# The w_out product of a hybrid block with seven block products per pair of row tiles

**Trace summary.** How to read it: one execution, slowest core, us unless ns; L and a number is a source line. 1 busy time by engine, 2 the same in 40 slices (tenths; PEclk the granted TensorE clock), 3 DMA queues, 4 the chain that set the end, 5 groups by cost and what they waited for, 6 DMA issues and landing times.

```text
span 684.9 us, 11666 instructions; the slowest of 8 cores (683.1 to 684.9 us)
## 1 busy us (share of the span) xinstructions
PE 663.4 (97%) x3617; PEld 333.2 (49%) x3678; DVE 381.9 (56%) x846; ACT 290.0 (42%) x614; POOL 174.7 (26%) x263
## 2 busy tenths in 40 slices
PE   5899999999999999999999999999999999999995
PEld 2655444475455454554444444444444444444442
DVE  3674687532654636333457676684555555555556
ACT  4672343242322223222577777733433233323445
POOL 2000265130313213010365576640101010101000
PEclk9999999999999999999999999999999999999998
DMA  8891258960095831319092040055343445344503
GB/s 199 225 276 30 34 76 126 149 96 4 3 152 79 136 63 14 64 24 146 3 144 40 7 73 1 1 123 139 77 125 98 124 109 131 93 115 117 138 16 124
DMA packets 57102, 63.29 MB, mean 92 GB/s; under 512 B 33617, under 2 KB 39889, under 8 KB 57042
## 3 DMA queue, kind: packets, MB, share of 16 engines
q0 software_dynamic: 17632, 27.56, 27.3%
q1 hardware_dynamic: 39120, 34.39, 18.3%
q10 hardware_dynamic: 290, 0.59, 0.3%
HBM read 74.10 MB, written 8.39 MB: 120 GB/s over the span
## 4 chain that ended last, share of the span: by engine, by line
PE 92%; DMA 3%; DVE 2%; issue 1%; ACT 1%; DVEq 0%; SPq 0%; ACTq 0%
PE ps L388 35%; PE ps L517 16%; PE ps L418 10%; PE ps L540 8%; PE ps L489 8%; PE ps L561 7%; DMA sb_mixT<-x 3%; PE ps L454 2%; PE ps L503 1%; PE ps L476 1%; PE ps L468 1%; PE ps L369 1%; PE ps L405 1%; DVE sb_regB L998 1%; DVE sb_regA L1028 0%
## 5 line engine op out<-in xcount | busy, mean ns | idle before, releaser
L388 PE MATMUL ps<-sb_regA,sb_regB 128*128 128x512 bf16 x1126 | 259.3, 378 | 2.1 <-ACT sb_regB L759 0.3
L388 PEld LDWEIGHTS ps<-sb_regA,sb_regB 128*128 128x128 bf16 x1160 | 110.2, 97 | 123.8 <-issue 0.2
L517 PE MATMUL ps<-sb_wout,sb_mixT 128*128 128x512 bf16 x500 | 112.5, 379 | 0.6
L759 ACT ACTIVATE sb_regB<-ps 128x512 bf16<-128x512 f32 (+1 forms) x85 | 48.5, 572 | 106.3 <-PE ps L418 49.4
L517 PEld LDWEIGHTS ps<-sb_wout,sb_mixT 128*128 128x128 bf16 x512 | 50.0, 98 | 59.9
L759 ACT ACTIVATE sb_mixT<-ps 128x512 bf16<-128x512 f32 x64 | 38.2, 597 | 85.4 <-PE ps L388 85.4
L1376 POOL TENSOR_TENSOR sb_mixT<-sb_mixT,sb_regB 128x512 bf16<-128x512 bf16 x32 | 37.0, 1156 | 140.7 <-DVE sb_regB L1081 136.1
L418 PE MATMUL ps<-sb_regA,sb_regB 128*128 128x410 bf16 x400 | 70.2, 336 | 0.0
L1074 DVE SCALAR_TENSOR_TENSOR sb_regB<-sb_regB,sb_convw 128x512 bf16<-128x512 bf16 x56 | 59.1, 1056 | 6.2 <-DVE sb_regB L1070 0.5
L540 PE MATMUL ps<-sb_regB,sb_regA 128*128 128x512 bf16 x252 | 57.7, 379 | 0.2
L561 PE MATMUL ps<-sb_regB 128*128 128x512 bf16 x243 | 55.9, 379 | 1.2 <-DVE sb_regA L1168 0.9
(11 more groups left out here) (136 smaller groups left out, 710.7 us busy)
## 6 DMA issues: line engine op xcount, KB each, us to landing
sb_regB<-w_in POOLq DMA_DIRECT2D x48, 256.0 KB, 7.0
sb_mixT<-x SPq DMA_DIRECT2D x16, 512.0 KB, 7.2
sb_regA<-x SPq DMA_DIRECT2D x16, 512.0 KB, 4.1
out<-sb_regA SPq DMA_DIRECT2D x14, 512.0 KB, 2.6
sb_wout<-w_kv POOLq DMA_DIRECT2D x4, 1024.0 KB, 13.3
sb_wout<-w_out POOLq DMA_DIRECT2D x4, 1024.0 KB, 11.9
sb_wout<-w_qt POOLq DMA_DIRECT2D x1, 2048.0 KB, 19.5
sb_wout<-w_xo POOLq DMA_DIRECT2D x1, 2048.0 KB, 19.8
```

Source lines behind the costliest of these rows:

```text
L388: ins = e.matmul(out=ps[:, :], lhsT=wblk[:, slot, k, :], rhs=hT[:, k, 2 + tg * 512:2 + (tg + 1) * 512], start=(k == 0), stop=(k == 7))
L517: ins = e.matmul(out=psf[S1B[cg]][:, :], lhsT=mixT[:, jc, t * 128:(t + 1) * 128], rhs=wout[:, jc, cg * 512:(cg + 1) * 512], start=(n == 0) ...
L759: e.activation(out=out, in_=psf[n % 3][:, 0:width], func=func).then_inc(s_of[g[0]], 1)
```

**Timings so far.**

- time, median of 3 runs: 686.84 us (686.15 to 819.66)
- span of the profiled execution, slowest of 8 cores: 684.9 us (cores 683.1 to 684.9)
- TensorE matmul busy: 663.4 us, 97%
- VectorE busy: 381.9 us, 56%
- ScalarE busy: 290.0 us, 42%
- GpSimd busy: 174.7 us, 26%
- granted TensorE clock, mean: 0.997 to 0.998 on all cores

**Reference program.**

```python
h = rms_norm(x, norm_mix_g)
x = x + mixer_sublayer(h, ...)     # ends in concatenate([a, bo]) (2048 wide) @ w_out (2048 x 1024)
h = rms_norm(x, norm_x_g)
m = rms_norm(mem, norm_mem_g)
x = x + memory_cross_attention(h, m, w_q, w_kv, w_xo)   # 4 heads, 256 memory rows
return rms_norm(x, norm_final_g)
```

**Change tried.** Row tiles 0, 1, 2 and 15 keep the plain product. Tiles 3 to 14 go in six pairs (a, b). For a pair, the left matrix is 2 x 2 blocks (tile a or b, first or second half of the 2048 channels) and w_out is 2 x 2 blocks (half of the channels, half of the 1024 columns). Seven products of blocks, eight matmuls each, take the place of eight. The sums of blocks that they need are made by VectorE: three differences of w_out blocks once (GpSimd makes a fourth, `t3`), and four sums of left blocks per pair, one of them written over the left block of tile b. The first product is in bank 6; ScalarE copies it to bank 7, onto which TensorE adds the later products, with two more copies by ScalarE to memory (`E5`, `U2`) that GpSimd adds to x. The x tiles have six buffers in place of four.

```diff
+        def pe_product(e, bank, lhs, rhs, first):
+            for k in range(8):
+                ins = e.matmul(out=psf[bank][:, :], lhsT=lhs[:, k, :], rhs=rhs(k), start=(first and k == 0),
+                               stop=(k == 7), skip_group_check=True)
+            ins.then_inc(s_pr, 1)
...
         def pe_attention(e):
...
-            for n in range(2, NT - 1):
-                pe_s1(e, n, 0)
-                pe_s1(e, n, 1)
-                pe_scores(e, n - 1, 0)
-                pe_scores(e, n - 1, 1)
-                if n < NT - 2:
-                    pe_out(e, n - 2, 0)
-                    pe_out(e, n - 2, 1)
...
+            for q in range(NPAIR):
+                a, b = pair(q)
+                pe_p1(e, q)
+                pe_p5(e, q)
+                pe_p6(e, q)
+                pe_scores(e, a - 1, 0)
+                pe_scores(e, a - 1, 1)
+                pe_p2(e, q)
+                pe_p3(e, q)
+                pe_p7(e, q)
+                pe_out(e, a - 2, 0)
+                pe_out(e, a - 2, 1)
+                pe_p4(e, q)
+                if q < NPAIR - 1:
+                    pe_out(e, a - 1, 0)
+                    pe_out(e, a - 1, 1)
+                pe_scores(e, a, 0)
+                pe_scores(e, a, 1)
...
+        def pe_p6(e, q):
+            a, b = pair(q)
+            if q == 0:
+                e.wait_ge(s_t, 4)
+            e.wait_ge(s_e1, q + 1)
+            e.wait_ge(s_lf, 4 * q + 3)
+            pe_product(e, BBANK, sums(q)[1], lambda k: T2[:, k, :], False)
...
+        def act_e1(e, q):
+            a, b = pair(q)
+            e.wait_ge(s_pr, 7 * q + 1)
+            e.wait_ge(s_xa1, 2 * a)
+            e.activation(out=psf[BBANK][:, :], in_=psf[ABANK][:, :], func=AF.Copy).then_inc(s_e1, 1)
...
         def act_attention(e):
...
+            for q in range(NPAIR):
+                a, b = pair(q)
+                act_e1(e, q)
+                act_e5(e, q)
+                act_u2(e, q)
+                if q == 0:
+                    act_sqb(e, 0)
+                act_exp(e, a - 1)
+                act_sqa(e, a)
+                act_sqb(e, a - 2)
+                act_sqa(e, b)
+                if q < NPAIR - 1:
+                    act_sqb(e, a - 1)
+                act_exp(e, a)
...
+        def dve_t(e, no, half):
+            r = slice(4 * half, 4 * half + 4)
+            out, in0, in1 = ((T1, B12, B11), (T2, B22, T1), (T4, B21, T2))[no]
...
+            e.tensor_tensor(out=out[:, r, :], in0=in0[:, r, :], in1=in1[:, r, :], op=ALU.subtract).then_inc(s_t, 1)
...
+        def dve_left(e, q):
+            a, b = pair(q)
+            S1, S2, S4 = sums(q)
...
+            e.tensor_tensor(out=S1, in0=left(b, 0), in1=left(b, 1), op=ALU.add).then_inc(s_lf, 1)
+            e.wait_ge(s_lf, 4 * q + 1)
+            e.tensor_tensor(out=left(b, 0), in0=left(a, 0), in1=left(b, 0), op=ALU.subtract).then_inc(s_lf, 1)
+            e.tensor_tensor(out=S2, in0=S1, in1=left(a, 0), op=ALU.subtract).then_inc(s_lf, 1)
+            e.wait_ge(s_lf, 4 * q + 3)
+            e.tensor_tensor(out=S4, in0=left(a, 1), in1=S2, op=ALU.subtract).then_inc(s_lf, 1)
...
         def dve_attention(e):
...
+            for q in range(NPAIR):
+                a, b = pair(q)
+                if q >= 1:
+                    dve_fin(e, a - 3)
+                dve_share(e, a - 2)
+                dve_max(e, a - 1, 0)
+                dve_max(e, a - 1, 1)
+                dve_block(e, q, 4, ABANK, a, 0, 0)
+                dve_share(e, a - 1)
+                dve_block(e, q, 5, CBANK, a, 1, 2)
+                dve_cast(e, a)
+                dve_block(e, q, 6, BBANK, b, 1, 1)
+                if q < NPAIR - 1:
+                    dve_left(e, q + 1)
+                if q == 0:
+                    dve_fin(e, 0)
+                dve_add2(e, a - 2, 0)
+                dve_add2(e, a - 2, 1)
+                dve_block(e, q, 7, BBANK, b, 0, 0)
+                dve_cast(e, b)
+                if q < NPAIR - 1:
+                    dve_add2(e, a - 1, 0)
+                dve_fin(e, a - 2)
+                if q < NPAIR - 1:
+                    dve_add2(e, a - 1, 1)
+                dve_max(e, a, 0)
+                dve_max(e, a, 1)
...
+        def pool_pre(e, q):
+            a, b = pair(q)
...
+            e.tensor_tensor(out=x1(b)[:, 512:1024], in0=x1(b)[:, 512:1024], in1=E5, op=ALU.add).then_inc(s_px, 1)
...
+            e.tensor_tensor(out=x1(a)[:, 512:1024], in0=x1(a)[:, 512:1024], in1=U2, op=ALU.add).then_inc(s_px, 1)
```

More of the change, by code:

```diff
@@ L20 @@
 STAGE = list(range(5, 16)) + [1, 2]
-NX1 = 4
+NX1 = 6
+NREG = 3
+NPAIR = 6
 NS2 = 3
-REGB = 35200
+REGB = 36224
 W_EL = 8192
@@ L164, in build_program @@
         wout = sb("wout", [128, 16, 1024], BF16)
-        kT = sb("kT", [128, 8, 256], BF16)
-        vT = sb("vT", [128, 8, 256], BF16)
+        kvT = sb("kvT", [128, 16, 256], BF16)
         ident = sb("ident", [128, 128], BF16)
@@ L174, in build_program @@
         mhalf = sb("mhalf", [128, 4], F32)
+        epsb = sb("epsb", [128, 1], F32)
         regB = sb("regB", [128, REGB], BF16)
@@ L178, in build_program @@
         psT = {b: psf[b][:, :].bitcast(BF16) for b in range(4, 8)}
+        kT, vT = kvT[:, 0:8, :], kvT[:, 8:16, :]
         hT = regA[:, 0:16400].rearrange("p (k n) -> p k n", k=8)
@@ L225, in build_program @@
         WcT = ar.alloc([8, 128], BF16)
-        gub = vT[:, :, :].rearrange("p c m -> p (c m)").rearrange("p (a b) -> p a b", a=4)
-        gv = [gv0, kT[:, :, :].rearrange("p c m -> p (c m)").rearrange("p (a b) -> p a b", a=4)]
+        gub = vT.rearrange("p c m -> p (c m)").rearrange("p (a b) -> p a b", a=4)
+        gv = [gv0, kT.rearrange("p c m -> p (c m)").rearrange("p (a b) -> p a b", a=4)]
         grow = Rb.rearrange("p h s -> p (h s)")
@@ L238, in build_program @@
         km = ar.alloc([8, 1024], BF16)
+        U2 = ar.alloc([512], F32)
         assert ar.off <= late_end, (ar.off, late_end)
+        x1f = regB[:, W_EL:W_EL + 2048].bitcast(F32)
+        assert W_EL + 2048 <= x1_off
         ar = Arena(regA, 16400)
-        x1 = ar.alloc([NX1, 1024], F32)
+        x1a = ar.alloc([4, 1024], F32)
         gfin = ar.alloc([1024], F32)
@@ L245, in build_program @@
         sq2 = ar.alloc([1024], BF16)
-        ar = Arena(regB, late_end + NSLOT * 1024)
+        S1h = ar.alloc([8, 128], BF16)
+        ar = Arena(regB, REGB)
         ar.off = late_end
@@ L263, in build_program @@
         d13, r13, troot = ar.alloc([1], F32), ar.alloc([1], F32), ar.alloc([1], F32)
+        T2, T4 = ar.alloc([8, 512], BF16), ar.alloc([8, 512], BF16)
+        x1e = ar.alloc([1024], F32)
+        E5 = ar.alloc([512], F32)
+        T1 = kvT[:, :, :].rearrange("p c m -> p (c m)").rearrange("p (k n) -> p k n", k=8)
+        B11, B12 = wout[:, 0:8, 0:512], wout[:, 0:8, 512:1024]
+        B21, B22 = wout[:, 8:16, 0:512], wout[:, 8:16, 512:1024]
         xg14 = x1T[:, :, :, :].rearrange("p a k t -> p (a k t)").bitcast(F32)
@@ L272, in xst, with x1, pair, s1no @@
             return mixT[:, STAGE[i % NXS if i < 16 else i - 14], :].bitcast(F32)
+        def x1(t):
+            s = t % NX1
+            return x1a[:, s, :] if s < 4 else (x1e, x1f)[s - 4]
+        def pair(q):
+            return NREG + 2 * q, NREG + 2 * q + 1
+        def s1no(t):
+            return t if t < NREG else NREG
+        def left(t, kh):
+            return mixT[:, 8 * kh:8 * kh + 8, t * 128:(t + 1) * 128]
+        def sums(q):
+            t = pair(q)[0] - 2 if q else 2
+            return S1h, left(t, 0), left(t, 1)
+        def t3(k):
+            return mixT[:, 2 * k:2 * k + 2, 0:256]
         def yrow(j):
@@ L293, in build_program @@
         s_wsb, s_tril, s_gfin = sem("wsb"), sem("tril"), sem("gfin")
-        s_x = {i: sem("x%d" % i) for i in NORM}
+        s_x = [sem("x%d" % n) for n in range(8)] + [sem("mem%d" % n) for n in range(2)]
         s_wb = [sem("wb%d" % n) for n in range(NSLOT)]
@@ L299, in build_program @@
         s_wv = [sem("wv%d" % n) for n in range(2)]
+        s_t, s_t3, s_lf, s_pr = sem("t"), sem("t3"), sem("lf"), sem("pr")
+        s_e1, s_e5, s_u2, s_px = sem("e1"), sem("e5"), sem("u2"), sem("px")
         s_x1 = [sem("x1_%d" % n) for n in range(NX1)]
-        s_st = [sem("st%d" % n) for n in range(NX1)]
+        s_st = [sem("store%d" % n) for n in range(NX1)]
         s_xh, s_gmix8 = sem("xh"), sem("gmix8")
@@ L333, in build_program, with x_landed @@
         s_q15, s_t15, s_d15, s_r15, s_g15, s_f15 = sem("q15"), sem("t15"), sem("d15"), sem("r15"), sem("g15"), sem("f15")
+        def x_landed(e, i):
+            if i < 16:
+                e.wait_ge(s_x[i % 8], 16 * (i // 8 + 1))
+            else:
+                e.wait_ge(s_x[i - 9], 16)
         def back_of(i):
@@ L357, in build_program @@
         S1B, SCB, OUTB, XTB, PTB = (6, 7), (0, 1), (2, 3), 4, 5
+        ABANK, BBANK, CBANK = 6, 7, 4
         SPB = (3, 4, 5)
@@ L522, in pe_xT @@
             e.wait_ge(s_xb, t + 1)
-            e.wait_ge(s_spt, 32)
+            e.wait_ge(s_xa1, 28)
```

(237 more changed lines are left out.)

45 lines of the change are left out of this document (22 added, 23 removed).

**Estimate beforehand.** The prediction took TensorE to bound the kernel where the change acts: 686.84 - 10.4 us of removed matmuls + 2.8 us of waits = 679.2 us. It gave 679 us, range 676 to 688.

**Outcome.** New time over old: 0.9854, so faster.

The changed kernel took 676.53 us (median of 4 runs, 676.2 to 676.62) against 686.5 us for the kernel before on the same chip. The ratio is 0.9854, with a 95% interval of 0.9842 to 0.9866: 10.0 us less, 9.2 to 10.8.

A forecast was written before the change was run, and what follows sets the result against it.

The forecast's parts named there:

- the prediction's main term: w_out products of six pairs: eight matmuls fewer per pair at 0.216 us each, 10.4 us off TensorE's chain.
- The price of 0.216 us: Cost of one w_out matmul on TensorE, from 6.91 us for the 32 matmuls of one row tile's product.
- The step that was off: Waits of TensorE: 0.3 us per pair, 1.8 us, plus 1 us at the start for the differences of w_out.
- The two narrow margins: Per pair: VectorE's add frees the second output's bank 0.2 us early; ScalarE's first copy done at 3.2 us, needed at 3.45.
- at most 3.4: VectorE's four added bf16 operations on 128x1024 in each pair: at most 3.4 us together.
- The way to the other side: VectorE's sums at 795 ns per 512 elements, 6.4 us per pair: bank 2.8 us late, 696 us; no chance stated.

**Why the prediction was right, and where its sum was off.**

**The cause.** The kernel became 10.0 us faster (9.2 to 10.8) because TensorE, which works almost without a gap in this part, has 48 matmuls of 512 columns less to do, and 48 x 0.216 us are 10.4 us. That was the prediction's main term. It was shown by putting an eighth product of eight matmuls back into each pair and leaving all else as in the changed kernel: it took 687.24 us against 688.0 us for the kernel before, ratio 0.9994 (0.9984 to 1.0005). The price of 0.216 us held too: a pair takes 25.90 us, 215.8 ns for each of its 120 matmuls. The Trainium skill, TensorE: Matmul & The Clock Gate, section "Wait — 56ns, not 53.3ns?", states 215.7 ns from start to start at 512 columns and full clock; the trace agrees.

**The step that was off.** The prediction allowed 2.8 us for waits, 0.3 us in each of six pairs and 1 us at the start where the differences of w_out are made. This is the mis-sized term. Without any of the added work on the other engines, the time from the first w_out product to the last matmul was 211.23 us, with it 211.97: the additions cost 0.74 us. Of that 0.52 us is one wait in the first pair, and about 0.2 us falls ahead of it, where the differences of w_out are made and the first attention output starts that much late; the five other pairs lose nothing. A wait near the end became 0.35 us shorter. No term of the prediction had it; it is there in every kernel with the new order of the work, with or without the additions, and what in that order makes it was not tested. 10.36 - 0.74 + 0.35 is 9.97 us, which is what the stretch from the first w_out product to the last matmul lost (221.94 to 211.97).

**The two narrow margins.** The prediction named two events that come just before TensorE needs them. Both were named rightly, and both are what they were said to be: places in an order, not loads. The add behind VectorE's four sums of left blocks was to free the bank of a pair's second attention output 0.2 us before TensorE needs it; it does so with about 0.4 us to spare in a steady pair, and not in the first, where a final scaling of 1.28 us stands between the sums and the add and makes the 0.52 us wait. The four sums take 2.80 us, 0.69 us each, where the prediction went by at most 3.4; with four more sums ahead of it the add came 2.9 us later and the output 2.5 us late. ScalarE's copy of the first product into the bank of the third was to be done 0.25 us ahead; with that copy made twice, four of the six third products started 0.55 us late (the others 0.64 and 0.69) for a copy that ended 0.68 us later, so the margin is 0.13 us. A margin that small still costs nothing in a steady pair: the third product's matmuls start 1.73 us behind those of the second, though their weights are loaded 0.18 us late.

**The way to the other side.** The prediction's strongest way to a longer time was that VectorE's sums run at half speed beside GpSimd, as such operations did in the first part of the kernel by their mean (795 ns per 512 elements). That reading of the mean was wrong: of the 32 operations 21 took 0.42 to 0.47 us, some of them beside GpSimd, and ten, all beside GpSimd's multiplications, took 0.83 to 1.40 us and in one case 4.38. So such an operation can take twice its time or more, but where it did, one of GpSimd's operations of 512 columns ran at the same moment. In the changed kernel one sum of the first pair took 1.46 us in place of 0.69, while GpSimd made its w_out difference (timeline of the changed kernel):

```profile
481.90 5.02 POOL L1667 TENSOR_TENSOR sb_mixT<-sb_wout 128x512 bf16<-128x512 bf16 x4
482.23 1.46 DVE L1401 TENSOR_TENSOR sb_mixT<-sb_mixT 128x1024 bf16<-128x1024 bf16 x1
```

In a steady pair GpSimd's two adds lie at 541.3 to 544.3 us and the sums at 551.8 to 554.6. These never meet, so this way stayed closed. The Trainium skill, GPSIMD Engine Reference, section "1. Specifications", says that GpSimd shares its SBUF interfaces with VectorE and that VectorE's operations of two SBUF inputs contend there; the trace agrees, 1.46 against 0.69 us.

How much hangs on the margin was under-told. With eight sums in each pair in place of four the kernel took 705.15 us, 2.55% more than the kernel before the change. The bank of the second attention output then came 2.5 us late in four pairs and 3.7 us in the first, 13.7 us; the start of the first pair lost 5.6 us more; and 9.4 us came from TensorE's clock, which fell behind the waits. The prediction priced its own bad way, 2.8 us in six pairs, at 16.8 us of waiting alone.

**What to carry to other kernels.**

When the engine that bounds a stage never waits, taking work off it pays nearly in full (here 10.0 of 10.4 us), if each thing that is put on other engines ends before that engine asks for it: check this event by event in the order of the programs, not by busy shares. Margins of 0.13 and 0.4 us were enough here, but a wait of 2.5 us cost up to 4.2 us, as the first matmuls behind it ran at half speed. To learn what a saving rests on, put back the saved work alone, and to learn a margin, make the work ahead of it once more.

**What was not expected of the hardware.**

- TensorE's clock. In the kernel with the sums made twice, TensorE's matmuls started 2.5 us late (2.34 us idle in the trace) in each of four pairs, after more than 25 us of work without such a wait. Behind three of these waits the next 16 matmuls took 5.14 us in place of 3.45; behind the fourth, of the same length (ahead of 577.02 us), 3.45 us. Six of the other cores show three of four as well, one all four. Behind the wait of 5.6 us at the start of the first pair eight matmuls took 3.37 us, 421 ns each, in place of 1.73; the granted clock there was 0.50 to 0.55 of full speed, which is the level of 1.2 in place of 2.4 GHz. The Trainium skill, TensorE: Matmul & The Clock Gate, section "Wait — 56ns, not 53.3ns?", gives 426.7 ns at 512 columns for the lower level; the trace is close to it.
- A bank that ScalarE wrote takes matmuls at the usual price: the 96 matmuls of the group that holds a pair's third product, the first onto the bank that ScalarE copied into, have a mean of 379 ns like all others, and the eight of one such product take 1.72 us (540.23 to 541.95). The Trainium skill, PSUM — Partial Sum Buffer, section "PSUM: the matmul accumulator", says that writes by ScalarE leave untouched the bits by which a matmul adds or overwrites. No run here tests that; the trace shows only that it costs no time.
